# An SSD scan in a hybrid decoder trunk: the bf16 copy of the state made by a second addition in place of a cast

**Profiler page.** How to read it: one execution, slowest core, us unless ns; L and a number is a source line. 1 busy time by engine, 2 the same in 40 slices (tenths; PEclk the granted TensorE clock), 3 DMA queues, 4 the chain that set the end, 5 groups by cost and what they waited for, 6 DMA issues and landing times.

```text
span 942.9 us, 17676 instructions; the slowest of 8 cores (933.3 to 942.9 us)
## 1 busy us (share of the span) xinstructions
PE 809.7 (86%) x5878; PEld 445.0 (47%) x5968; DVE 576.7 (61%) x896; ACT 584.7 (62%) x1030; POOL 196.1 (21%) x226
## 2 busy tenths in 40 slices
PE   1789979998967799989999997999887679998995
PEld 0234444443544466664445444554354446665442
DVE  0499755856489356544757475675558935654476
ACT  2561366765379999993332145666548999998332
POOL 1010000027698300001000000004769820000000
PEclk9999989999978799999999998999997889999998
DMA  8892203120000394009870220220000049300045
GB/s 192 253 136 35 34 1 40 17 40 0 1 2 2 66 230 154 2 2 164 211 145 5 31 34 1 40 34 24 1 1 2 1 97 242 112 1 3 0 179 179
DMA packets 46210, 63.99 MB, mean 68 GB/s; under 512 B 5318, under 2 KB 25338, under 8 KB 46042
## 3 DMA queue, kind: packets, MB, share of 16 engines
q1 hardware_dynamic: 25034, 43.52, 15.3%
q0 software_dynamic: 20224, 18.99, 15.2%
q10 hardware_dynamic: 864, 0.35, 0.2%
HBM read 64.74 MB, written 17.45 MB: 87 GB/s over the span
## 4 chain that ended last, share of the span: by engine, by line
PE 66%; DVE 10%; ACT 10%; issue 9%; POOL 2%; DMA 1%; SPq 1%; DVEq 0%; ACTq 0%; POOLq 0%
PE psa L390 21%; PE psa L757 11%; PE psa L692 8%; PE psa L646 4%; PE psa L712 4%; PE psa L506 4%; ACT xn_sb L880 2%; PE psa L409 2%; PE psa L398 2%; PE psa L675 2%; DVE scr_sb L1068 2%; DVE xn_sb L1227 1%; DMA xT_sb<-xT 1%; PE psa L489 1%; PE psa L680 1%
## 5 line engine op out<-in xcount | busy, mean ns | idle before, releaser
L390 PE MATMUL psa<-xn_sb,ring 128*128 128x512 bf16 (+1 forms) x1087 | 252.3, 388 | 3.7 <-ACT scr_sb L832 1.8
L390 PEld LDWEIGHTS psa<-xn_sb,ring 128*128 128x128 bf16 (+1 forms) x1112 | 110.8, 101 | 136.3 <-issue 18.0
L880 ACT ACTIVATE xn_sb<-psa 128x1024 bf16<-128x1024 f32 (+2 forms) x160 | 138.2, 894 | 6.4 <-PE psa L712 1.6
L786 ACT ACTIVATE xn_sb<-xT_sb 128x512 bf16<-128x512 f32 x96 | 58.7, 627 | 90.1 <-DVE xT_sb L1282 76.7
L1068 DVE SCALAR_TENSOR_TENSOR scr_sb<-scr_sb,vec_sb 128x1024 f32<-128x1024 f32 x72 | 92.1, 1284 | 36.2 <-ACT scr_sb L832 31.2
L1318 POOL DMA_DIRECT2D ring<-w_in x14 | 12.5, 892 | 470.6 <-PE psa L390 277.5
L1282 DVE TENSOR_TENSOR xT_sb<-xT_sb,psa 128x512 f32<-128x512 f32 x64 | 43.8, 685 | 50.0 <-PE psa L757 50.0
L880 ACT ACTIVATE ring<-psa 128x1024 bf16<-128x1024 f32 (+1 forms) x80 | 71.6, 895 | 4.2 <-PE psa L712 1.5
L692 PE MATMUL psa<-xn_sb,scr_sb 128*128 128x512 bf16 (+3 forms) x226 | 63.2, 357 | 6.5 <-ACT xn_sb L880 2.9
L692 PE MATMUL psa<-xn_sb,ring 128*128 128x512 bf16 (+3 forms) x222 | 60.2, 343 | 6.9 <-DVE xn_sb L1227 3.1
L1025 DVE SCALAR_TENSOR_TENSOR xn_sb<-xT_sb,vec_sb,scr_sb 128x512 bf16<-128x512 f32 x64 | 43.8, 746 | 32.1 <-ACT scr_sb L795 32.1
(11 more groups left out here) (185 smaller groups left out, 1508.6 us busy)
## 6 DMA issues: line engine op xcount, KB each, us to landing
xT_sb<-xT SPq DMA_DIRECT2D x64, 256.0 KB, 13.3
x1T<-xT_sb SPq DMA_DIRECT2D x32, 256.0 KB, 8.1
xT_sb<-x1T SPq DMA_DIRECT2D x32, 256.0 KB, 14.0
outT<-xT_sb SPq DMA_DIRECT2D x32, 256.0 KB, 2.7
ring<-w_in POOLq DMA_DIRECT2D x6, 1024.0 KB, 18.1
ring<-w_in POOLq DMA_DIRECT2D x6, 768.0 KB, 8.9
ring<-w_out POOLq DMA_DIRECT2D x2, 1024.0 KB, 20.1
scr_sb<-w_out POOLq DMA_DIRECT2D x4, 512.0 KB, 28.6
```

The lines of the kernel that those rows point to most:

```text
L390: ins = pe.matmul(ps[psi][0:m, :], lhsT=W(s, kc, c0, m), rhs=XN(tb, kc), start=kc == 0, stop=kc == 7)
L786: act.activation(out=XN(tb, c), in_=XT(c, tb * 512, 512), func=AF.Square).then_inc(*sq_ok.did(n, tb, c))
L880: act.activation(out=PT(p)[:, 0:w], in_=psa[:, scores_in(p):scores_in(p) + w], func=AF.Exp, scale=scale).then_inc(*p_act.did(l, p))
```

**Timings so far.**

- median of 3 runs: 945.29 us (942.64 to 945.54)
- span of the profiled execution, slowest core (6): 942.9 us
- spans of all cores: 933.3 to 942.9 us
- granted TensorE clock, die 0 / die 1: 0.959 / 0.953
- busy PE / DVE / ACT / POOL: 86% / 61% / 62% / 21%
- chain that ended last: PE 66%, DVE 10%, ACT 10%, issue 9%, POOL 2%
- the scans: about 258 to 313 us and 702 to 757 us

**Task.**

```python
def ssd_chunked(xh, dt, a, bh, ch):
    ...
    scores = jnp.einsum('bclhn,bcshn->bhcls', cc, bc) * segsum_exp(a_cs)
    y_diag = jnp.einsum('bhcls,bcshp->bclhp', scores, xd)
    decay_states = jnp.exp(a_cs[..., -1:] - a_cs)
    states = jnp.einsum('bclhn,bhcl,bclhp->bchpn', bc, decay_states, xd)
    chunk_decay = jnp.exp(a_cs[..., -1])

    def step(carry, inp):
        st, dec = inp
        return carry * dec[..., None, None] + st, carry
    ...
    y_off = jnp.einsum('bclhn,bchpn,bhcl->bclhp', cc, prev, jnp.exp(a_cs))
    return (y_diag + y_off).reshape(b, s, h, p)
```

**Change tried.** In chunks 1 to 14 the cast of Sf to Sb is left out. Sb is written by an addition of Sf and the state product into a bf16 output, and the same addition into Sf follows. Both stand behind TensorE's L556 product of the chunk, which reads the old Sb. GpSimd's decay waits for the addition into Sf. L556 waits for the scaled product of the chunk before, which reads bank 5. In chunk 0 both forms are copied from PSUM.

```diff
@@ tensor
                     if c >= 1:
-                        on.wait_ge(*y_dve.at(l, c - 1, "Sb"))
+                        on.wait_ge(*y_dve.at(l, c - 1, "y1" if c >= 2 else "Sb"))
@@ vector
                     on.wait_ge(*ssd_mm.at(l, c, "S"))
+                    if c == 0:
+                        dve.tensor_copy(out=Sb, in_=ps[7][:, 0:384]).then_inc(*y_dve.did(l, c, "Sb"))
                     if c >= 1:
                         on.wait_ge(*sm_ok.at(l, c))
+                        on.wait_ge(*ssd_mm.at(l, c, "off"))
+                        if c < 15:
+                            dve.tensor_tensor(out=Sb, in0=Sf, in1=ps[7][:, 0:384], op=ALU.add).then_inc(*y_dve.did(l, c, "Sb"))
                         dve.tensor_tensor(out=Sf, in0=Sf, in1=ps[7][:, 0:384], op=ALU.add).then_inc(*y_dve.did(l, c, "S"))
-                        on.wait_ge(*ssd_mm.at(l, c, "off"))
                         if c >= 3:
                             on.wait_ge(*g_ok.at(l, c - 2, "y"))
                         dve.tensor_tensor(out=h6(y), in0=h6(ps[5][:, 0:384]), in1=b6(SM["ecs"], c),
                                           op=ALU.mult).then_inc(*y_dve.did(l, c, "y1"))
                     else:
                         dve.tensor_copy(out=Sf, in_=ps[7][:, 0:384]).then_inc(*y_dve.did(l, c, "S"))
-                    if c < 15:
-                        on.wait_ge(*y_dve.at(l, c, "S"))
-                        dve.tensor_copy(out=Sb, in_=Sf).then_inc(*y_dve.did(l, c, "Sb"))
@@ gpsimd
                     if c < 15:
-                        on.wait_ge(*y_dve.at(l, c, "Sb"))
+                        on.wait_ge(*y_dve.at(l, c, "S"))
                         pool.tensor_tensor(out=h6(Sf), in0=h6(Sf), in1=b6(SM["cdb"], c + 1), op=ALU.mult).then_inc(*sm_ok.did(l, c + 1))
```

**After the run.** Run time stayed within half a per cent, down by 0.27%.

| | before | after |
|---|---|---|
| median, 22 runs each | 945.40 us | 943.38 us |
| ratio after / before, 95% interval | | 0.9973 [0.9961, 0.9984] |
| profiled execution: span of the slowest core | 942.9 us | 942.3 us |
| mean span of the 8 cores, profiled execution | 940.4 us | 937.3 us |
| both scans, first copy of the state out of PSUM (L1139; L1131 after) to attention's first context product (L712), mean of 8 cores | 118.4 us | 114.6 us |

The ratio makes 2.5 us (1.5 to 3.7) of 945.4. It was measured over runs that a disturbance did not touch; the medians count all.

What follows compares the result with a forecast made beforehand. The scan was taken as a ring of four engines, bounded most often by VectorE, with ScalarE capping the rest; 3.9 + 3.4 - 3 = 4.3 us less gave 941.0 us, range 936.5 to 944.8.

Steps and rivals of the forecast that it cites:

- The shorter operation: In the scan, the second addition takes 548 ns where the cast averaged 677: 0.13 us a chunk, 3.9 us for 30.
- The earlier decay: In the scan, GpSimd's decay starts some 0.5 us earlier; half of VectorE's 6.8 us wait for it, 3.4 us, gained.
- The wait for the product that reads the old copy: In the scan, the first addition waits 0.3 to 0.5 us more for L556 in 4 to 5 chunks a layer: 3 us lost.
- VectorE's wait for the state product: In the scan, VectorE already waits 1.3 us a layer for TensorE's L548 before the change.
- The path to the other side: In the scan, L556 waits in nearly every chunk, 12 us against 7.3, kernel about 950 us; slower given 0.08.
- ScalarE as the cap: In the scan, ScalarE, busy 89%, caps the rest of the gain; no separate size given.
- the one behind the sum: After the scan, work starts earlier by the 4.3 us gained and is otherwise as before.

**Why the prediction was right, and what its terms were worth.**

The main cause of the gain: in the scan, VectorE's cast of the state from SBUF to SBUF is held while a GpSimd multiply that started ahead of it runs (0.35 us by itself, up to 1.11 us under one on the slowest core, 674 ns on average over all), and GpSimd's next decay waited for it. The addition that replaces it reads the product from PSUM and takes 0.55 us whatever GpSimd does, and as it doesn't need the finished f32 state, it could go ahead of it, and the decay start one operation earlier. The two scans together became 3.8 us shorter (118.4 to 114.6 us), the kernel by a ratio of 0.9973 (0.9961 to 0.9984), 2.5 us. The addition alone, with the decay as late as before, shortened the scans by 1.5 us; the earlier decay gave 2.3 more.

Forecast were 4.3 us less, 941.0. The median of 943.38 lies in the range of 936.5 to 944.8, and the direction held, but the size was too large, and the outcome given the best chance, faster by over 0.3% (0.62), did not come: 0.27% falls in the middle one (within 0.3%, 0.30), with an interval that reaches over its edge.

**The shorter operation, 0.13 us in each of 30 additions, 3.9 us.** The durations were as forecast: the addition took 551 ns, the cast had averaged 677. With the second addition alone, and the decay as late as before, the scans lost 1.5 us and the kernel showed no change (1.0005, 0.9989 to 1.0021). Right in kind and more than twice too large, as part came back as a wait of the same addition for TensorE's product that reads the old copy (L556): 5.3 us in that kernel, 2.2 us with the whole change. One row was misread: the cast of 0.35 us at 275.43 was taken for one beside an idle GpSimd, but a multiply started 0.05 us behind it and took 1.14 us. Casts with GpSimd idle do take 0.35 us (32 of them on the 8 cores, 346 to 361 ns), so that the term doesn't change; who starts first was not seen.

The Trainium skill, "SBUF — State Buffer", section "Who interferes with whom", says that of a VectorE cast in a two-port mode and a GpSimd instruction the one that issues first keeps the shared ports for its whole length while the other is blocked, and that a VectorE instruction with at most one SBUF input outside these modes doesn't contend with GpSimd. The traces agree in kind: a cast that started 0.15 us after a GpSimd multiply ended 0.2 us behind it, after 1.06 us; where the cast started first it took 0.35 us and the multiply 1.14 to 1.16 instead of 1.00; and the additions and products that read PSUM stayed at 535 to 557 ns.

**The earlier decay, half of 6.8 us, 3.4 us.** VectorE's wait for the decay fell from 6.8 to 2.8 us in both layers, on the slowest core of each. In the scans the step from the late decay to the early one was worth 2.3 us. A cost of the new order was put at nothing: the scaled product and the addition that reads it are now neighbours in 18 of the 30 chunks, and start 0.65 us apart where operations that don't need each other's result start 0.47 us apart, 3.4 us of VectorE's time in both scans. On core 1 of after:

```profile
298.33 0.55 DVE L1140 TENSOR_TENSOR scr_sb<-psa,yT_sb 128x384 f32<-128x384 f32 x1
...
298.98 0.56 DVE L1153 TENSOR_TENSOR scr_sb<-scr_sb,psa 128x384 f32<-128x384 f32 x1
```

This term also holds only because the operation changed with it, and that the prediction did not see: with the order alone, the cast kept and put ahead of the scaled product, the scans grew by 3.6 us and the kernel by 0.6%. There the cast averaged 750 ns instead of 674 (2.1 us for 28), and stood right behind the addition whose result it reads, 0.65 us after its start instead of 0.47 (5.1 us). The two parts aren't a sum of independent gains; the order is harmful with the one operation and useful with the other.

**The wait for the product that reads the old copy, 3 us given back.** The wait was counted for 4 to 5 chunks a layer and was there in 5 of both layers, 2.2 us; without it, with two buffers in turn, the scans became only 0.9 us shorter. (VectorE's wait for the state product, taken as 1.3 us a layer, makes 3.9 us in both layers of that core.) The path to the other side, this wait in nearly every chunk with 950 us as the outcome, did not come.

**ScalarE as the cap.** Right that a cap was near, not that it is ScalarE's alone: with the copy left out altogether, 28 operations of 0.55 us less, the scans lost only 0.6 us more. In the first half of layer 0's scan GpSimd is busy 20.9 of 22 us, in the second ScalarE 20.8 of 22.

The sum for the scans came near, 4.3 us forecast and 3.8 measured, by luck: gains of 7.3 us were forecast where two buffers, which take the wait away, show 4.7, and 3 us given back where it is 0.9.

**The step that failed for the kernel's time is the one behind the sum: "the work after the scan starts earlier by as much and is otherwise as before".** Of the 3.8 us the kernel shows 2.5 (1.5 to 3.7). Attention behind a changed scan isn't as before: in its first 5 us TensorE ran at a granted clock of 0.50, its lower level throughout, on each of 16 cores in either layer, against 0.54 to 0.66 on each of 16 without the change. Layer 1's attention took 107.8 us with the whole change and 107.3 with layer 1 alone changed, instead of 106.8; layer 0's took 107.5 and 107.4 instead of 107.0 and 107.2. In one execution of the kernel with two buffers, four cores at 0.50 took 107.7 us for the same attention that four at 0.69 to 0.70 did in 106.8 to 107.0. Why the lower level reaches further behind these scans is open; it isn't their shortness alone, as in the kernel without a copy, with scans shorter still, 7 of 8 cores had 0.66 in layer 1.

The stretch between layer 0's attention and layer 1's scan took 1.0 us longer in the profiled execution of the kernel after. In a kernel that is unchanged up to there it took 275.1 to 279.3 us from core to core, so that this can't be put down to the change from one execution, nor be ruled out.

With one layer alone changed, the mean core gained 1.9 us (layer 0) and 1.7 (layer 1), as much as the scans within the error of 0.3. The slowest core, which is the kernel's time, gained 1.3 us (-0.1 to 2.7) and 1.6 (0.5 to 2.7): together 2.9, near the 2.5 of the whole change, and no clear difference from the mean core. The cores differ by more than the change already ahead of the scans: in one execution of the kernel before, the first scan starts at 249.1 us on one core and at 258.7 on another.

**What to carry to other kernels.**

A cast from SBUF on VectorE has no fixed duration while GpSimd works on SBUF; where the same value can be formed again from PSUM, that can be cheaper though it takes longer alone (0.55 us against 0.35), and it needn't wait for the value it stands in for. Keep operations that read each other's result apart: neighbours of that kind started 0.65 us apart here, others 0.47. Test a new operation and a new order apart, as one may need the other. Measure a stage from the same event on both sides; a copy that comes second after a change hides 0.47 us. When a stage ahead of a TensorE-bound one changes, read the granted clock just behind the seam before counting the gain in full.

**What the runs showed of the hardware that was not expected.**

- Between a VectorE cast of 128x384 from f32 in SBUF to bf16 and a GpSimd multiply on SBUF it went by who started first. The cast behind the multiply was held to 0.2 us after its end, up to 1.26 us in all instead of 0.35, and the multiply took its 1.00 us. The cast ahead of the multiply took 0.35 us, and the multiply 1.15.
- VectorE operations that wait for the result of the one just ahead (both 128x384) started 0.65 us after it, others 0.47 us, though both kinds show a duration of 0.55 us.
- TensorE's clock at the start of attention differed with the scan ahead of it: 0.50 with the changed scan, 0.54 to 0.66 with the unchanged one, over 5 us, on 16 of 16 cores each in either layer. In one execution of one kernel the two cases differed by 0.7 to 1.0 us of attention.
- Leaving out 28 VectorE operations of 0.55 us moved two scans by 0.6 us, where the engine had been busy 24.84 of 26 us with them. A busy share of 96% didn't mean that the engine set the pace; ScalarE was busy 24.55 us in the same 26.
